# Shift row of the key/value norm added on TensorE with one-row products

## The diff under test

For norm 2 alone VectorE no longer adds the shift row: it writes only the scaled row. TensorE makes each transposed block in PSUM from two products that accumulate: one with the shift row as one row of contraction (128 values of the shift against a broadcast one), then an ordinary fp32 product of the scaled block with the identity instead of the transpose instruction. TensorE also waits once for the load of the shift row.

```diff
@@ norm_dve_rows
             hr = norm_row(n, t)
             if t >= 2 and n not in (1, 4):
                 dve.wait_ge(n_T, TT * n + t - 1)
+            if n == 2:
+                dve.scalar_tensor_tensor(hr, X[:, t, :], rstd[:, t:t + 1], v["S"], ALU.mult, ALU.mult).then_inc(n_rows, 1)
+                return
             o.step(dve.scalar_tensor_tensor(hr, X[:, t, :], rstd[:, t:t + 1], v["S"], ALU.mult, ALU.mult))
             dve.tensor_tensor(hr, hr, v["B"], ALU.add).then_inc(n_rows, 1)
@@ norm_pe
+            if n == 2:
+                shift = norm_views(n)["B"]
+                if t == 0:
+                    pe.wait_ge(mod_in, 48 * n + 16)
+                for k in range(KD):
+                    to = AUX[:, 2 * (t % 2) + k // 4, (k % 4) * P:(k % 4 + 1) * P]
+                    cols = slice(k * P, (k + 1) * P)
+                    nc.tensor.matmul(to, shift[0:1, cols], ONES[0:1, 0:1].to_broadcast([1, P]), start=True, stop=False)
+                    last = nc.tensor.matmul(to, hr[:, cols], ident, start=False, stop=True)
+                last.then_inc(n_T, 1)
+                return
             for k in range(KD):
                 q = 2 * (t % 2) + k // 4
                 last = nc.tensor.transpose(AUX[:, q, (k % 4) * P:(k % 4 + 1) * P], hr[:, k * P:(k + 1) * P], ident)
             last.then_inc(n_T, 1)
```

## What the kernel has to compute

```python
def _rmsnorm(x, g):
    xf = x.astype(jnp.float32)
    y = xf * lax.rsqrt(jnp.mean(xf * xf, axis=-1, keepdims=True) + EPS)
    return (y * g.astype(jnp.float32)).astype(x.dtype)

def _modulate(h, shift, scale):
    return h * (1 + scale[:, None, :]) + shift[:, None, :]

def _shared_kv(x, c_act, ada_w, ada_b, norm_g, w_kv, k_norm):
    bsz, seq, _ = x.shape
    shift, scale = jnp.split(c_act @ ada_w + ada_b, 2, axis=-1)
    h = _modulate(_rmsnorm(x, norm_g), shift, scale)
    kv = h @ w_kv
    ...
```

## The kernel as it stood

| what | value |
|---|---|
| median of 3 runs | 2266.39 us (2265.86 to 2272.16) |
| the profiled execution | 2272.88 us, span 2270.8 us |
| PE busy | 2046.3 us (90%), 9456 matmuls |
| DVE busy | 1724.1 us (76%) |
| ACT busy | 1268.2 us (56%) |
| mean granted TensorE clock | 0.94 |
| the stretch of norm 2 and its combine | about 1238 to 1275 us of the span |

### Its profile

One profiled execution on the slowest core, in us unless ns is written; L12 is line 12 of the kernel. 1 busy time (PEld: TensorE's weight loads), 2 busy tenths in 40 slices (PEclk: granted clock), 3 DMA queues, 4 the chain that ended last, 5 costly groups with the idle time before them and its releaser, 6 DMA issues.

```text
span 2270.8 us, 29863 instructions
## 1 busy us (share of the span) xinstructions
PE 2046.3 (90%) x9456; PEld 1654.0 (73%) x9456; DVE 1724.1 (76%) x1573; ACT 1268.2 (56%) x1197; POOL 284.8 (13%) x281
## 2 busy tenths in 40 slices
PE   4899999998699999999995798787699999999993
PEld 2768586867588888888884686556578888888882
DVE  4858677776788888888886844566578888888884
ACT  1232323234377777777775344554367777777772
POOL 1000000002312022111110000001211101112100
PEclk8899999997799999999998899888699999999996
DMA  7655646464699999999996222103499999999992
GB/s 272 222 177 174 205 157 222 157 222 146 257 353 362 387 385 380 374 372 372 382 375 232 77 80 84 42 33 108 160 367 381 376 371 383 368 393 378 370 353 113
DMA packets 147985, 603.15 MB, mean 266 GB/s; under 512 B 23864, under 2 KB 32120, under 8 KB 94049
## 3 DMA queue, kind: packets, MB, share of 16 engines
q1 hardware_dynamic: 128368, 560.00, 65.6%
q0 software_dynamic: 19568, 42.56, 5.4%
HBM read 591.60 MB, written 31.00 MB: 274 GB/s over the span
## 4 chain that ended last, share of the span: by engine, by line
PE 80%; DVE 8%; DMA 4%; issue 3%; ACT 3%; POOL 1%; DVEq 0%; ACTq 0%; POOLq 0%; SPq 0%
PE acc L281 17%; PE acc L283 17%; PE acc L282 17%; PE aux L281 6%; PE aux L283 6%; PE aux L282 6%; PE aux L1621 2%; PE aux L612 1%; DVE scratch L400 1%; PE aux L633 1%; PE acc L922 1%; DMA w_raw<-in_ada_w 1%; PE aux L356 1%; PE aux L407 1%; PE aux L1707 1%
## 5 line engine op out<-in xcount | busy, mean ns | idle before, releaser
L269 ACT ACTIVATE w_hi<-w_raw 128x2048 fp32r<-128x2048 f32 x312 | 597.6, 1917 | 356.2 <-PE acc L283 150.1
L276 DVE TENSOR_TENSOR w_lo<-w_raw,w_hi 128x2048 fp32r<-128x2048 f32 x312 | 712.3, 2289 | 67.6 <-ACT w_hi L269 58.2
L281 PE MATMUL acc<-w_hi,act_hi 128*128 128x512 f32 (+1 forms) x1856 | 710.0, 383 | 19.9 <-issue 8.6
L283 PE MATMUL acc<-w_hi,act_lo 128*128 128x512 f32 (+1 forms) x1856 | 700.5, 377 | 0.0
L282 PE MATMUL acc<-w_lo,act_hi 128*128 128x512 f32 (+1 forms) x1856 | 700.0, 377 | 0.0
L281 PEld LDWEIGHTS acc<-w_hi,act_hi 128*128 128x128 f32 x1856 | 353.3, 190 | 99.1 <-issue 28.1
L276 DVE TENSOR_TENSOR w_lo<-w_raw_more,w_hi 128x2048 fp32r<-128x2048 f32 x140 | 321.0, 2293 | 104.3 <-ACT w_hi L269 104.3
L283 PEld LDWEIGHTS acc<-w_hi,act_lo 128*128 128x128 f32 x1856 | 352.5, 190 | 64.3
L282 PEld LDWEIGHTS acc<-w_lo,act_hi 128*128 128x128 f32 x1856 | 353.1, 190 | 60.2
L269 ACT ACTIVATE w_hi<-w_raw_more 128x2048 fp32r<-128x2048 f32 x140 | 268.1, 1915 | 67.7 <-PE acc L283 40.8
L281 PE MATMUL aux<-w_hi,act_hi 128*128 128x512 f32 x624 | 249.4, 400 | 5.3 <-DVE act_lo L774 5.3
(11 more groups left out here) (268 smaller groups left out, 1956.9 us busy)
## 6 DMA issues: line engine op xcount, KB each, us to landing
w_raw<-in_moe_w SPq DMA_DIRECT2D x280, 1024.0 KB, 7.1
w_raw_more<-in_moe_w SPq DMA_DIRECT2D x140, 1024.0 KB, 7.1
w_raw<-in_ada_w SPq DMA_DIRECT2D x48, 1024.0 KB, 5.3
w_raw<-in_ret_w_in SPq DMA_DIRECT2D x24, 1024.0 KB, 5.2
w_raw<-in_kv_ada_w SPq DMA_DIRECT2D x8, 1024.0 KB, 5.2
w_raw<-in_ret_w_out SPq DMA_DIRECT2D x8, 1024.0 KB, 5.0
x_hat<-scratch POOLq DMA_DIRECT2D x16, 512.0 KB, 3.8
w_raw<-in_kv_w SPq DMA_DIRECT2D x8, 1024.0 KB, 5.9
```

Of the source, the lines that this page charges most:

```text
L269: eng.activation(WH[:, wslot, :], raw_slot(rslot), ACT.Copy).then_inc(hi_done, 1)
L276: eng.tensor_tensor(WL[:, wslot, :], raw_slot(rslot), WH[:, wslot, :].bitcast(F32), ALU.subtract).then_inc(raw_used, 1)
L281: nc.tensor.matmul(out_ap, ah, wh, start=first, stop=False)
L283: return nc.tensor.matmul(out_ap, al, wh, start=False, stop=last)
```

## Expected

The prediction took VectorE to bound this stage: tile 2 ends 2.0 us earlier, tile 3 gives back 0.9 us, the clock gains 0.5 us, leaving 1.6 us, cut to 1 us for row-count changes: 2265.4 us, range 2260.5 to 2272.5.

## Measured

Run time went up by 1.2%.

The changed kernel takes 2294.55 us (median of 4 runs, 2291.54 to 2298.49) against 2266.12 us (median of 4). The ratio is 1.012, with a 95% interval of 1.01 to 1.0139: 28 us slower, above the top of the forecast's range.

A forecast was written before the change was run, and what follows sets the result against it.

The forecast's parts named there:

- VectorE sets the pace, and three adds ahead of tile 2 are worth 3.7 us: Norm 2: VectorE runs without a gap while TensorE waits; dropping three 1.23 us adds brings tile 2 to TensorE 3.7 us earlier.
- A fp32 product of 128 columns costs 0.22 us at the lower clock, like a transpose: Norm 2 tiles on TensorE: eight more products at 0.22 us each add about 1.75 us a tile at the lower clock.
- That one row of contraction costs as much as 128 rows: Shift products of norm 2: assumed equal in cost to 128-row products, the condition for 1.75 us more a tile.
- Changing the row count may cost something: Switches between one row and 128 rows at each of 64 products: the gain was lowered from 1.6 to 1 us.
- The busier TensorE gets its upper clock sooner, 0.5 us: Norm 2 on TensorE: more work should make the clock rise sooner, a gain of about 0.5 us.
- The strongest way to the other side, 2271 us by a drain of every product: Norm 2 tiles: every product drains before the next, 0.47 us apiece, about 2271 us; slower by over 0.3% had chance 0.10.

## Looking back

### Why the forecast was wrong

**The main cause.** The change makes TensorE alternate between products of one row and of 128 rows of contraction. At each change of the row count the next weights are not loaded ahead: their load begins only when its own product begins, within 0.1 us of the recorded end of the product before. That makes 0.72 us from product to product at the lower clock and 0.41 us at the upper one, against 0.43 and 0.22 us where all products have 128 rows. With nothing but the shift product widened to 128 rows, so that nothing alternates, the kernel took 2269.06 us instead of 2294.55 us. With the one-row products kept but eight of them together, it took 2275.12 us. It is the alternation, 16 times a tile, and not the one row nor the number of products. The forecast allowed 0.6 us for all these changes, and they cost 25.5 us with what followed from them: TensorE became the engine that sets the pace, and its clock stayed at the lower level.

The Trainium skill, "TensorE: Matmul & The Clock Gate", section "The mechanism" of its Part 3, says that a weight load is pulled ahead of running matmuls when its row groups do not conflict or when it goes to the background weight buffer. The trace shows loads pulled ahead between products of 128 rows (0.2 us before their product), and none at a change between 1 and 128 rows. Its line "LDWEIGHTS overlaps with in-flight MATMULs only when row_grp differs" does not hold here: loads overlap between products with the same 128 rows. The measurement decides.

**Where the time went.** Length of the stage from the first combine pass to the first score product:

| kernel | stage us | step |
|---|---|---|
| before | 153.8 | |
| adds left out, transposes kept | 150.2 | -3.6 |
| eight fp32 products a tile instead of the transposes | 151.1 | +0.9 |
| shift products added, 128 rows | 156.6 | +5.5 |
| shift products with one row, alternating | 179.3 | +22.7 |

Each length is that of one profiled execution. The step of 0.9 us is not clear of noise: the medians of these two kernels are 2262.62 and 2260.71 us, the other way round.

The last step splits by the traces. In the change tiles 0 to 2 take 34.4 us; 47 times a product waits 0.295 us longer (0.7225 - 0.4275 us), which makes 13.9 us, and the other 20.5 us are 48 products at the lower clock. With 128 rows the 48 products took 14.3 us, since the clock rose in between, so the clock is 6.2 us; but TensorE then stood idle for 4.1 us ahead of tile 2. That gives 13.9 + 6.2 - 4.1 = 16.0 us. Tile 3 takes 7.4 us instead of 3.5 us, and the first projection runs at the lower clock for longer, 1.3 us in its tile 0 and about 2 us in its tile 1. Together that is 23 us, against the 22.7 us of the table.

**Step by step.**

- *VectorE sets the pace, and three adds ahead of tile 2 are worth 3.7 us.* Right: with the adds left out and nothing else the transposes of tile 2 began 3.8 us earlier in the stage, the stage was 3.6 us shorter and the kernel took 2262.62 us against 2265.87 us. But this holds only while TensorE is the one that waits.
- *A fp32 product of 128 columns costs 0.22 us at the lower clock, like a transpose.* Wrong by a factor of two. The trace of before had a group of fp32 products marked x4 that took 0.87 us, and it was read as four products. Each fp32 product leaves two records, so it was two products of 0.43 us. That could be seen before the run: the group's line has 160 records in the whole span where the loops of the attention make 80 products. The Trainium skill, "FP8 and Floating Point Precision", section "TensorE Precision Notes", says that true FP32 takes four passes through the array. By that rule an estimate for 128 columns at 1.2 GHz is 4 x 128 / 1.2 = 427 ns, and the trace agrees (0.43 us). At 0.43 us a product the work of a tile is 16 x 0.43 = 6.9 us at the lower clock instead of 3.7 us, and the sum is no gain any more: the kernel with 128-row shift products measured 3 us slower than before. Its 2269.06 us would still have been within the forecast's range. That one row of contraction costs as much as 128 rows was right where one-row products follow one another (eight in 3.71 us).
- *Changing the row count may cost something.* The gain was cut from 1.6 us to 1 us for it, so 0.6 us stood for all 64 products, with no row behind it. This term was the miss. It is 0.29 us a change at the lower clock, 13.9 us for three tiles alone, and about 0.19 us at the upper one. The trace of before showed it where the attention goes from a 128-row transpose to 64-row score products:

```profile
1400.47 0.47 PE L1696 MATMUL aux<-table,w_raw 128*128 128x128 f32 x1 [5.52 <-DVE w_raw L1926]
...
1400.87 0.51 PEld L1688 LDWEIGHTS acc<-scratch 64*128 64x128 f32 x4 [0.22 <-issue]
1400.87 1.65 PE L1688 MATMUL acc<-scratch 64*128 64x384 f32 x4
```

  The transpose takes 0.40 us to the next start, where the first transpose of a tile of the norm takes 0.27 us at the same clock, and the load of the 64-row product begins with its matmul, after 0.22 us of "issue": the same pattern as in the change.
- *The busier TensorE gets its upper clock sooner, 0.5 us.* Wrong in sign. The granted clock was 0.50 through 34.4 us in which TensorE counted as busy all the time, and in tile 3 it fell from 1.00 to 0.50 while TensorE counted as busy. In the run with 128-row shift products it rose less than 4 us into tile 0, and in the run with eight one-row products together after 7.4 us. The Trainium skill, "TensorE: Matmul & The Clock Gate", Part 1, says that sustained work brings the upper clock; here that holds of the stream of 128-row products and fails of the alternating one, which the profile calls 100% busy.
- *The strongest way to the other side, 2271 us by a drain of every product.* It was near the mechanism, and was given little weight (0.10 for slower by over 0.3%). The stops come at changes of the row count alone, but in the change every product is one. The price was the recorded length of a lone transpose, 0.47 us, taken for that of an fp32 product, where the products of the change follow one another every 0.72 us. And it did not ask what happens to VectorE when a tile takes longer on TensorE than on VectorE. VectorE then waited 31.9 us for high parts (ScalarE's copies of the transposed blocks), and all of TensorE's excess counted.

What stays open: whether the stop belongs to any change of row count or only to those seen (1 and 128, 128 and 64 rows). Whether the stops or the one-row products held the clock down is open too: with eight one-row products together it did not rise over the 3.7 us of the one-row products, only behind the 128-row ones, and no run has stops without one-row products.

### What to carry to other kernels

Don't interleave TensorE products of one row of contraction with products of 128 rows: either widen the small one to 128 rows (the first column of the identity picks row 0 of a broadcast tile) or put those of one kind together. Count records before pricing an fp32 product from a trace, as each has two. Look at the time from one product's start to the next and at whether a weight load begins ahead of its product or only with it, as the busy share hides a stop. Idle time of the loads marked "issue" is a hint and no proof: in the kernel before, fp32 products of 512 columns have 0.24 us of it ahead of each load and still follow one another evenly, every 0.43 us a record. Work moved off the engine that sets the pace is worth its time only up to the point where the engine that takes it becomes slower per tile: here 3.6 us were to be had, and even without the stops the added products cost 6.4 us.

### What was not expected of the hardware

- A change between one row and 128 rows stops the loading of weights ahead: 0.72 against 0.43 us from product to product at the lower clock, 0.41 against 0.22 us at the upper.
- A one-row fp32 product of 128 columns costs as much as one of 128 rows: 0.43 us at the lower clock.
- The granted clock can stay at 0.50 for 34 us while the busy share of TensorE is 100%, and fall from 1.00 to 0.50 in such a stretch.
